# Dilated-window attention and HGRN2 layer: the d=4 and d=1 bands cut to their occupied quarters, the first loads spread over two issuing engines, output block 0 moved up

## The chip, the cores and the metric

The kernel runs on one Trainium2 chip, on 8 cores, each of which computes one of the 8 batch elements by itself, with no exchange between cores. The metric is device time in microseconds (us) of the slowest core.

Engines are named as in the profile: PE (TensorE, with PEld for its weight loads), DVE (VectorE), ACT (ScalarE), POOL (GpSimd), SP (SyncE, which here only issues DMAs; SPq and ACTq are rows in which SP and ACT issue one).

## The reference, cut to what matters

One layer on x of 4096 tokens by 1024 features per core: an RMS norm, one projection to 4096 columns, then two branches whose gated results are concatenated, projected, added to x and normed.

```python
DILATED_PATTERNS = ((128, 1), (512, 4), (2048, 16))   # (window, dilation)
...
q, k, v = 8 heads of 64, partial rotary on q and k
for (w, d) in DILATED_PATTERNS:
    # query t attends t, t-d, ..., t-w: on each of the d residue sequences
    # a causal band of width 128, in blocks of 128 queries
    dist = ATTN_BLOCK + qi - kj
    band = (dist >= 0) & (dist <= span)            # span = 128
num = sum(wts[i] * outs[i]);  den = sum(wts[i] * denominator[i])
attn = num / den ; y_attn = head_rmsnorm(attn) * silu(ag)
y_hgrn = head_rmsnorm(hgrn2(hq, hf, hi)) * silu(hg)      # 4 heads, chunks of 64
x = x + concat(y_attn, y_hgrn) @ w_out ; return rmsnorm(x)
```

A block of 128 queries therefore needs two blocks of 128 keys, its own (below the diagonal) and the one before (above it). Seen in quarters of 64 by 64, the 256 x 128 rectangle has two that are empty: the later keys of the own block against the earlier queries, and the earlier keys of the block before against the later queries.

## The kernel before, in words

Three stages follow one another on each core. **The projection stage** (functions ending in `_p`) makes 8 rounds of 512 tokens; each round does 32 projections of 8 matmuls on PE with the HGRN2 recurrence woven between, and queries, keys, values and gates go out to scratch memory in HBM. **The attention stage** (`_b`) reads them back. **The output stage** (`_c`) makes 32 blocks of 16 matmuls of 512 columns (`out_products`), adds x and norms.

The attention stage is 8 *stretches* s: two heads (pair c = s mod 4) over one half b of the sequence (b=0 in stretches 0 to 3, b=1 in 4 to 7). Each stretch is a list of *units* (`units`, the order written out there), and a unit is: scores on PE into one of two PSUM tiles `psc` (`scores`, L1471), one exp on ACT over both heads (`unit`, L1532), a mask, and four units later (`LAG`) the products with the values on PE into `pO` (`values`, L1502). Masks of the `a`, `p4` and `d4` units are made on POOL by `affine_select` (L1640 to L1655), those of `d1` and `p1` on DVE by a product with `msk` (L1579).

- A stretch with b=0 has 4 `a` units (d=16) and then 4 *blocks* of 512 queries, each with two `d4` and two `d1` units: 20 units. With b=1 there are 8 `a` units (d=16 has keys in front too), a `p4` and a `p1` unit (keys that lie ahead of the half), and the 4 blocks: 26 units.
- A `d4` or `d1` unit takes two key blocks of 128 and multiplies each with 256 queries (its own block and the next), so it makes 4 matmuls of 256 columns (two heads, in the two halves of PE's rows) and an exp of 128 x 1024. The part of the next block is kept in `P4`/`P1` until that block's values.
- At the end of a block DVE adds `pO` and the d=16 part (L1596), ACT squares it (L1541), PE sums over the head with the value columns' denominator weighted in (L1514, L1515), ACT takes ln and exp (L1547, L1551), and DVE scales and gates (L1607, L1615). These follow the block's last unit by 4, 6, 8 and 10 units. DVE also takes each d=16 group out of PSUM (L1589).
- PE, ACT and DVE run one program each in a fixed order. PE and ACT go through units in pairs: two scores, then two values of four units before. PE can be two scores ahead of ACT, since `psc` has two tiles.

SP issues the loads of the next stretch once the previous one is through (`sp_b`). The first stretch's are issued by ACT inside the last projection round: `first_keys_queries` (keys, queries, four loads of V4) after the first queries' eviction, `first_values` (the mask table AM, V16, V1) after the last keys' eviction. Output block 0 stands on PE ahead of the last of the 32 sums (`norm_sums(31)`), blocks 1 to 31 behind it.

## Time and profile before

| | us |
|---|---|
| median of 3 runs | 950.44 |
| lowest and highest of them | 948.53, 1019.93 |
| the profiled execution, its own time | 950.82 |
| its span on the slowest core (core 1), first to last instruction | 949.2 |
| spans of the 8 cores | 941.6 to 949.2 |
| PE busy / ACT / DVE / POOL, core 1 | 845.3 / 608.8 / 594.6 / 433.4 |

The profile is of one execution; all rows are of core 1, whose time starts at its first instruction. 950.82 lies 1.6 us above the span and 0.4 us above the median. "Busy" is the union of an engine's instructions; a matmul's end is modelled, so each row of matmuls ends some 0.2 us after the last of them began. PEclk is the granted TensorE clock, 1.00 for 2.4 GHz and 0.5 for 1.2 GHz.

### The profile page before, as it was taken

What the parts mean: (1) busy time and instruction counts of PE and PEld (TensorE: products, weight loads), DVE (VectorE), ACT (ScalarE), POOL (GpSimd) and SP (SyncE); (2) the same over time, 40 slices, a digit from 0 to 9 for tenths busy, and PEclk for the clock granted to TensorE, in tenths of its full rate; (3) what the DMA queues carried; (4) which work ended last, traced back from release to release, by engine and by line L of the source; (5) the groups of instructions that cost most, each with busy time, mean ns of one, the idle gap of its engine ahead of it and who ended that gap; (6) DMA issues with size and microseconds to landing.
All of it is one profiled execution on the core that took longest, in us unless ns stands there. A gap on an engine that the chain in (4) does not pass through costs nothing.

```text
span 949.2 us, 20336 instructions; the slowest of 8 cores (941.6 to 949.2 us)
## 1 busy us (share of the span) xinstructions
PE 845.3 (89%) x5792; PEld 455.0 (48%) x5792; DVE 594.6 (63%) x888; ACT 608.8 (64%) x966; POOL 433.4 (46%) x474
## 2 busy tenths in 40 slices
PE   2779999999999999999999887787798888799996
PEld 1234445445445444454454444554465566544443
DVE  5256466376476465664751623888876777787776
ACT  3436567457466565674674556988889889854444
POOL 5214435545356257156352464664686686500000
PEclk9989999999999999999999997988999999999999
DMA  8995512414215114125121456567785662589994
GB/s 180 172 199 144 156 62 88 141 40 139 78 57 173 40 67 159 42 72 163 36 73 61 119 160 173 98 152 159 204 206 157 173 186 60 195 275 301 331 334 184
DMA packets 126874, 137.85 MB, mean 145 GB/s; under 512 B 67120, under 2 KB 108848, under 8 KB 126256
## 3 DMA queue, kind: packets, MB, share of 16 engines
q1 hardware_dynamic: 106528, 107.85, 37.6%
q0 software_dynamic: 10112, 12.58, 8.5%
q10 hardware_dynamic: 10128, 16.12, 5.7%
q8 instruction: 52, 0.85, 0.4%
q14 instruction: 54, 0.44, 0.2%
HBM read 104.55 MB, written 42.47 MB: 155 GB/s over the span
## 4 chain that ended last, share of the span: by engine, by line
PE 59%; DVE 12%; ACT 10%; issue 10%; DMA 6%; ACTq 1%; POOL 1%; DVEq 1%; SPq 0%; POOLq 0%
PE pp L473 25%; PE pO L1502 7%; PE pc L1449 6%; PE pc L1451 6%; PE pp L471 5%; DMA W_aq<-w_in 4%; PE psc L1471 4%; DVE CUM L912 4%; ACT P L1532 4%; ACT Pa L1532 1%; PE ptr L497 1%; ACT E L733 1%; DVE accF L1596 1%; DVE Y1b L1607 1%; DMA v_scr<-vst 1%
## 5 line engine op out<-in xcount | busy, mean ns | idle before, releaser
L1532 ACT ACTIVATE P<-psc 128x1024 bf16<-128x1024 f32 (+2 forms) x128 | 114.8, 957 | 17.2 <-PE psc L1471 17.0
L1067 POOL TENSOR_TENSOR qdec<-QS,E 128x512 bf16<-128x512 f32 x32 | 46.7, 1459 | 153.2 <-ACT E L736 114.0
L1471 PE MATMUL psc<-qTb,kTb 64*128 64x128 bf16 (+1 forms) x936 | 82.3, 290 | 25.9 <-ACT P L1532 15.4
L904 DVE CAST Vt<-pp 128x512 bf16<-128x512 f32 x32 | 21.4, 688 | 109.3 <-PE pp L471 108.9
L1502 PE MATMUL pO<-P,V 128*128 128x128 bf16 (+1 forms) x752 | 77.7, 250 | 11.2 <-ACT LNRb L1547 4.5
L1059 POOL TENSOR_SCALAR stB<-stS,gt 128x128 bf16<-128x128 f32 x96 | 56.2, 600 | 59.8 <-DVE stS L966 59.8
L1653 POOL TENSOR_SCALAR_AFFINE_SELECT P<-P 128x512 bf16<-128x512 bf16 x64 | 54.8, 861 | 61.9 <-ACT P L1532 61.9
L1075 POOL TENSOR_TENSOR yh<-Y,SG 128x512 bf16<-128x512 f32 x32 | 50.2, 1598 | 58.0 <-ACT SG L668 58.0
L1471 PEld LDWEIGHTS psc<-qTb,kTb 64*128 64x128 bf16 x936 | 43.3, 125 | 56.3 <-issue 51.1
L1502 PEld LDWEIGHTS pO<-P,V 128*128 128x128 bf16 x752 | 54.5, 105 | 32.8 <-issue 29.3
L473 PE MATMUL pp<-hnT,W_aq 128*128 128x512 bf16 x256 | 61.8, 391 | 4.9 <-DMA W_aq<-w_in 4.9
L1449 PE MATMUL pc<-WO,yT 128*128 128x512 bf16 x256 | 65.7, 379 | 0.0
L1451 PE MATMUL pc<-WO,yhl 128*128 128x512 bf16 x256 | 65.7, 379 | 0.0
L1709 ACT ACTIVATE junkc<-zt 128x1024 bf16<-128x1024 f32 x32 | 33.9, 1059 | 46.3 <-DVE zt L1735 46.3
L1579 DVE TENSOR_TENSOR P<-P,msk 128x1024 bf16<-128x1024 bf16 x64 | 48.0, 755 | 21.5 <-ACT P L1532 21.4
L1607 DVE SCALAR_TENSOR_TENSOR Y1b<-accF,CST,Rrb 64x512 f32<-64x512 f32 x64 | 59.5, 929 | 2.8 <-ACT Rrb L1551 1.8
L473 PE MATMUL pp<-hnT,W_ak 128*128 128x512 bf16 x256 | 60.5, 379 | 0.0
L471 PE MATMUL pp<-W_av,hnT 128*128 128x512 bf16 x256 | 60.5, 379 | 0.0
L471 PE MATMUL pp<-W_V,hnT 128*128 128x512 bf16 x256 | 58.2, 386 | 2.2 <-DMA W_V<-w_in 2.2
L1589 DVE COPY acc<-pO 128x1024 f32<-128x1024 f32 x32 | 38.8, 1219 | 33.9 <-PE pO L1502 33.9
L864 DVE SCALAR_TENSOR_TENSOR hn<-xt 128x1024 bf16<-128x1024 f32 x28 | 46.3, 1653 | 21.8 <-PE ptr L497 15.4
L1735 DVE TENSOR_TENSOR zt<-pc,zt 128x512 f32<-128x512 f32 x64 | 43.5, 687 | 25.9 <-PE pc L1451 25.9
(154 smaller groups left out, 1910.2 us busy)
## 6 DMA issues: line engine op xcount, KB each, us to landing
zt<-x SPq DMA_DIRECT2D x32, 512.0 KB, 9.9
out<-zt SPq DMA_DIRECT2D x32, 512.0 KB, 9.6
xt<-x ACTq DMA_DIRECT2D x24, 512.0 KB, 5.3
V<-v_scr SPq DMA_DIRECT2D x14, 768.0 KB, 8.1
v_scr<-vst SPq DMA_DIRECT2D x32, 192.0 KB, 1.9
qk_scr<-qst SPq DMA_DIRECT2D x32, 128.0 KB, 1.8
qk_scr<-kst SPq DMA_DIRECT2D x32, 128.0 KB, 1.9
yh_scr<-yh SPq DMA_DIRECT2D x32, 128.0 KB, 4.3
```

Of the source, the lines that this page charges most:

```text
L471: ins = e.matmul(out=pp[b][:], lhsT=act[:, dc, u * 128:(u + 1) * 128], rhs=W[k][:, dc, :], start=(dc == 0), stop=(dc == 7))
L473: ins = e.matmul(out=pp[b][:], lhsT=W[k][:, dc, u * 128:(u + 1) * 128], rhs=act[:, dc, :], start=(dc == 0), stop=(dc == 7))
L1059: e.tensor_scalar(out=stB[i % 2][:, c, :], in0=src, scalar1=gt[:, h, c:c + 1], scalar2=None, op0=ALU.mult).then_inc(s_stB, 1)
L1075: e.tensor_tensor(out=yh[h][:], in0=Y1[h][:], in1=SG[:, h, :], op=ALU.mult).then_inc(s_yh, 1)
L1449: e.matmul(out=bank_c(n, dh)[:], lhsT=yT[:, c, n * 128:(n + 1) * 128], rhs=WO[:, c, cols], start=(c == 0), stop=False)
L1451: ins = e.matmul(out=bank_c(n, dh)[:], lhsT=yhl[st][:, h, j:512:4], rhs=WO[:, 4 + h, cols], start=False, stop=(h == 3))
L1471: ins = e.matmul(out=like(t[:, hh, col:col + w], qs[1]), lhsT=kTb[s % 2][hp, ks], rhs=query_ap(qTb[s % 2], hh * 64, *qs), start=True, stop ...
L1502: ins = e.matmul(out=out, lhsT=vb[:, hh * 64:hh * 64 + 128], rhs=like(prob(gp)[:, hh, col:col + w], dims), start=g in opens and n_ == 0, s ...
L1532: e.activation(out=cols_of(prob(g)[:], g), in_=cols_of(psc[ring_of_unit[g] % 2][:], g), func=AF.Exp, scale=0.125).then_inc(s_exp, 1)
L1579: e.tensor_tensor(out=t, in0=t, in1=m, op=ALU.mult).then_inc(s_mskD, 1)
L1607: e.scalar_tensor_tensor(out=Y1b[hp, :], in0=accF[n % 2][hp, hh, :], scalar=CST[hp, C_AW + c:C_AW + c + 1], in1=Rrb[hp, :], op0=ALU.mult, ...
L1653: ins = e.affine_select(out=same, in_=same, pattern=[[0, 2], [0, 2], [1, 128]], compare_op=ALU.is_ge, fill=0.0, base=0, channel_multiplier=-1)
```

## The change

**Units.** A block of 512 queries now has three units instead of four:

- `A4` and `A1` (d=4 and d=1): for each of the four query blocks the 128 keys that straddle its start, 64 before and 64 after: 8 matmuls of 128 columns, all 128 queries against all 128 keys.
- `B`: the two quarters that are left of each of the eight query blocks (four of d=4, four of d=1): the earlier 64 queries with the 64 keys further back (into PSUM partitions 64 to 127), the later 64 queries with the last 64 own keys (partitions 0 to 63). That is 32 matmuls of 64 x 64 x 64 columns side by side in one PSUM tile, and one exp of 128 x 1024.
- `p4` and `p1` are gone, since a unit reaches its front keys itself. A stretch has 16 units (b=0) or 20 (b=1) instead of 20 or 26. The first block of a sequence makes its straddling units in two halves of rows.
- Values: `A4` and `A1` make 8 products of 128 columns each; `B` makes 32 of 64 columns, each over all 128 rows, from two masked copies of its exps: `PL` (DVE, a product with `mskB`) and `PH` (POOL, two selects that write another tile). POOL masks `A4` in two selects, DVE masks `A1`.
- The value tiles V4 and V1 start 64 positions earlier: V4 comes in 4 loads and a small one, V1 in one and a small one; their rows ahead of the sequence are set to zero by POOL.

**Order.** PE and ACT go unit by unit instead of by pairs: scores of unit g, values of unit g-4. The square, sum and scale of a block follow its last unit by 5, 6 and 7 units (the eviction by 4, as before).

**First loads.** SP issues keys and queries of stretch 0 at the head of its last round, ahead of the stores of the queries. ACT issues V4 in five pieces, V16, V1 in two and AM one at a time between its own instructions of that round.

**Output block 0** stands ahead of the sum 30 instead of 31.

The exps and squares of ACT, the evictions, scales and gates of DVE, and the 31 other output blocks stay as they are. Core of the diff:

```diff
         units = []
         for s in range(8):
             b, c = divmod(s, 4)
-            for n in range(4 if b == 0 else 8):
-                units.append((s, "a", n, 0))
-            if b:
-                units.append((s, "p4", 4, 0))
-                units.append((s, "p1", 4, 0))
+            for n in H4:
+                if b:
+                    units.append((s, "p", 2 * n))
+                    units.append((s, "p", 2 * n + 1))
+                else:
+                    units.append((s, "a", n))
             for st in range(4 * b, 4 * b + 4):
-                for kind in ("d4", "d1"):
-                    for k in range(2):
-                        units.append((s, kind, st, k))
+                for kind in ("A4", "B", "A1"):
+                    units.append((s, kind, st))
...
+        def parts_of(g):
+            res = []
+            for i, (d, r, j) in enumerate(blocks_of(g)):
+                if halves(g):
+                    res.append((d, r, j, LOW, 64 * i, 1))
+                    if j:
+                        res.append((d, r, j, HIGH, 64 * i, 0))
...
-        ADD_LAG, SQ_LAG, SUM_LAG, Y_LAG = LAG, LAG + 2, LAG + 4, LAG + 6
+        ADD_LAG, SQ_LAG, SUM_LAG, Y_LAG = LAG, LAG + 1, LAG + 2, LAG + 3
...
+                for d, r, j, rows, col, half in parts_of(g):
+                    ks = keys(d, r, first_key(d, j, rows, half), rows.stop - rows.start)
+                    first, dims = queries(d, r, j, half)
+                    w = 64 if half in (0, 1) else 128
                     for hh in range(2):
                         hp = slice(hh * 64, (hh + 1) * 64)
-                        ins = e.matmul(out=like(t[:, hh, col:col + w], qs[1]), lhsT=kTb[s % 2][hp, ks], rhs=query_ap(qTb[s % 2], hh * 64, *qs), start=True, stop=True)
+                        ins = e.matmul(out=like(t[rows, hh, col:col + w], dims), lhsT=kTb[s % 2][hp, ks], rhs=query_ap(qTb[s % 2], hh * 64, first, dims), start=True, stop=True)
...
             def norm_sums(n):
-                if n == NSUM - 1:
+                if n == NSUM - 2:
                     out_products(e, 0)
...
-            for step in range(0, NSTEP, 2):
-                for g in pair(step):
-                    scores(g)
-                for g in (step - LAG, step - LAG + 1):
-                    if 0 <= g < NU and has_values(g):
-                        values(g)
-                    if g == step - LAG:
-                        for n in pair_sums_at(step, SUM_LAG):
-                            norm_sums(n)
+            for step in range(NSTEP):
+                if step < NU:
+                    scores(step)
+                if 0 <= step - LAG < NU:
+                    values(step - LAG)
+                for n in sums_at(step, SUM_LAG):
+                    norm_sums(n)
...
+                elif kind == "B":
+                    for k, pattern in enumerate(([[0, 2], [0, 4], [-1, 64]], [[0, 2], [0, 4], [-1, 4], [-4, 16]])):
...
+                        ins = e.affine_select(out=dst, in_=src, pattern=pattern, compare_op=ALU.is_ge, fill=0.0, base=-64, channel_multiplier=1)
```

PE's row of work in a block of stretch 1, before (`psc<-` are scores, `pO<-` values; P_0, P_2, P_4 hold d=4, P_1, P_3, P_5 d=1; a row ends in its output's columns and count):

```order
L1471 MATMUL psc<-qTb,kTb 128x256 x8
L1502 MATMUL pO<-P_2,V_1 128x128 x2
L1502 MATMUL pO<-P_4,V_1 128x128 x2
L1502 MATMUL pO<-P_2,V_1 128x128 x2
L1502 MATMUL pO<-P_4,V_1 128x128 x2
L1502 MATMUL pO<-P_3,V_1 128x128 x2
L1502 MATMUL pO<-P_5,V_1 128x128 x2
L1502 MATMUL pO<-P_3,V_1 128x128 x2
L1502 MATMUL pO<-P_5,V_1 128x128 x2
L1471 MATMUL psc<-qTb,kTb 128x256 x8
```

and now (PA tiles hold A4 and A1, PL and PH the two masked copies of B; the PL and PH rows go on alternating to 32 products):

```order
L1504 MATMUL psc<-qTb,kTb 128x128 x8
L1536 MATMUL pO<-PA_1,V_1 128x4x32 x8
L1504 MATMUL psc<-qTb,kTb 64x64 x32
L1536 MATMUL pO<-PA_2,V_1 128x128 x8
L1504 MATMUL psc<-qTb,kTb 128x128 x8
L1536 MATMUL pO<-PL,V_1 128x64 x2
L1536 MATMUL pO<-PH,V_1 128x64 x2
L1536 MATMUL pO<-PL,V_1 128x64 x2
L1536 MATMUL pO<-PH,V_1 128x64 x2
```

Two scores, two values has become one and one, and the 32 products of 64 x 64 with the 32 of 64 columns are new forms.

ACT's program in the last projection round, before (`E` and `gt` are the decays, `kT` the transposed keys that PE waits for, `qst` the queries' eviction):

```order
L689 ACTIVATE qst<-pp 128x512
L1335 DMA kTb<-qk_scr 128x2048
L1336 DMA qTb<-qk_scr 128x2048
L1348 DMA V_0<-v_scr 128x4x192 x4
L733 ACTIVATE E_1<-CUM,lnA 128x512
L736 ACTIVATE E_1<-CUM 128x512
L741 ACTIVATE gt<-ga 128x4
L748 ACTIVATE kT<-ptr 128x512
```

and now:

```order
L702 ACTIVATE qst<-pp 128x512
L742 ACTIVATE E_1<-CUM,lnA 128x512
L745 ACTIVATE E_1<-CUM 128x512
L750 ACTIVATE gt<-ga 128x4
L757 ACTIVATE kT<-ptr 128x512
L702 ACTIVATE qst<-pp 128x512
L1364 DMA V_0<-v_scr 128x4x192
L735 ACTIVATE CUM<-TH,lbB,lbA 128x512
L757 ACTIVATE kT<-ptr 128x512
```

Six DMAs in a row have left the place ahead of `kT`; the first of the V4 pieces stands behind it.

PE's program at the end of the attention stage, before (`pc` is an output block, `wsum` a block's sum):

```order
L1502 MATMUL pO<-P_3,V_1 128x4x32 x2
L1449 MATMUL pc<-WO,yT 128x512 x4
L1451 MATMUL pc<-WO,yhl 128x512 x4
L1449 MATMUL pc<-WO,yT 128x512 x4
L1451 MATMUL pc<-WO,yhl 128x512 x4
L1514 MATMUL psc<-SQA,wsum 64x512
L1515 MATMUL psc<-SQA,wsum 64x512
```

and now:

```order
L1479 MATMUL pc<-WO,yT 128x512 x4
L1481 MATMUL pc<-WO,yhl 128x512 x4
L1479 MATMUL pc<-WO,yT 128x512 x4
L1481 MATMUL pc<-WO,yhl 128x512 x4
L1548 MATMUL pO<-SQA,wsum 64x512
L1549 MATMUL pO<-SQA,wsum 64x512
L1536 MATMUL pO<-PA_1,V_1 128x4x32 x8
L1548 MATMUL psc<-SQA,wsum 64x512
L1549 MATMUL psc<-SQA,wsum 64x512
```

The last values and the last sum now stand next to each other, with nothing of an output block between.

## Rows read from the trace of the kernel before

**Rows 1.** Busy time by stage: projection, attention, output (columns as in the header row)

```profile
core 1: us, PE busy (x) PEld busy (x) DVE busy (x) ACT busy (x) POOL busy (x), PEclk, DMA share, GB/s
0.00:570.00 570.00, 519.68 (x3096) 256.51 (x3097) 310.76 (x564) 324.96 (x555) 270.05 (x274) 0.99 0.41 109
570.00:831.00 261.00, 214.80 (x2186) 144.88 (x2185) 198.74 (x221) 227.92 (x279) 163.32 (x200) 0.91 0.63 160
831.00:950.00 119.00, 110.82 (x514) 53.62 (x512) 85.11 (x104) 55.96 (x133) 0.00 (x0) 0.99 0.86 284
```

**Rows 2.** The same view: stretch 1 (d=16, then blocks), stretch 6 (d=16, then blocks)

```profile
631.23:637.11 5.88, 4.96 (x58) 3.31 (x57) 5.50 (x6) 5.73 (x9) 4.73 (x4) 1.00 0.52 101
637.11:661.31 24.20, 18.61 (x177) 11.85 (x174) 20.47 (x23) 20.43 (x26) 12.66 (x16) 0.86 0.71 165
760.05:774.15 14.10, 13.10 (x143) 9.69 (x140) 10.04 (x12) 12.84 (x17) 12.38 (x17) 1.00 0.55 163
774.15:794.31 20.16, 16.71 (x178) 11.14 (x177) 15.51 (x19) 18.05 (x22) 11.36 (x15) 0.92 0.64 161
```

**Rows 3.** Timeline of ACT in stretch 1: start, length, instruction, idle before it

```profile
633.04 1.07 ACT L1541 ACTIVATE SQA<-accF 128x1024 bf16<-128x1024 f32 x1
633.99 1.94 ACT L1532 ACTIVATE Pa<-psc 128x1024 bf16<-128x1024 f32 x2
635.79 0.63 ACT L1547 ACTIVATE LNRb<-pO 128x512 f32<-128x512 f32 x1
636.57 0.63 ACT L1551 ACTIVATE Rrb<-LNRb 128x512 f32<-128x512 f32 x1
637.11 1.92 ACT L1532 ACTIVATE P<-psc 128x1024 bf16<-128x1024 f32 x2
...
651.57 1.06 ACT L1541 ACTIVATE SQA<-accF 128x1024 bf16<-128x1024 f32 x1 [2.19 <-DVE accF L1596]
```

**Rows 4.** Timeline of PE, single rows from several places: forms and their lengths

```profile
536.65 0.31 PE L516 MATMUL pa<-qdec,kinv 128*64 128x64 bf16 x4
536.90 0.29 PE L519 MATMUL pa<-qdec,kinv 128*128 128x64 bf16 x4
...
577.74 0.68 PE L1471 MATMUL psc<-qTb,kTb 64*128 64x128 bf16 x8 [0.23 <-ACT Pa L1532]
...
641.14 0.38 PE L1514 MATMUL psc<-SQA,wsum 128*64 128x512 bf16 x1 [0.54 <-ACT P L1532]
641.14 0.40 PE L1515 MATMUL psc<-SQA,wsum 128*64 128x512 bf16 x1
...
785.70 0.39 PE L1471 MATMUL psc<-qTb,kTb 64*128 64x256 bf16 x4 [0.52 <-ACT P L1532]
...
787.56 0.30 PE L1471 MATMUL psc<-qTb,kTb 64*128 64x128 bf16 x4
...
789.18 1.05 PE L1502 MATMUL pO<-P,V 128*128 128x128 bf16 x16 [0.40 <-ACT LNRb L1547]
```

**Rows 5.** The page's costliest groups, one row: POOL's first select of a d=4 unit

```profile
L1653 POOL TENSOR_SCALAR_AFFINE_SELECT P<-P 128x512 bf16<-128x512 bf16 x64 | 54.8, 861 | 61.9 <-ACT P L1532 61.9
```

**Rows 6.** Timeline of ACT, its DMA issues and PE in the last projection round

```profile
525.92 2.58 ACTq L1348 DMA_DIRECT2D V<-v_scr  x4
...
528.66 0.72 ACT L733 ACTIVATE E<-CUM,lnA 128x512 f32<-128x512 f32 x1 [4.03 <-DMA qk_scr<-qst]
...
530.62 0.58 PE L506 MATMUL ptr<-identb,kinv 128*128 128x128 bf16 x4 [3.07 <-ACT kT L748]
...
545.65 2.24 ACTq L1353 DMA_DIRECT2D V<-v_scr  x1
...
548.88 0.28 PE L516 MATMUL pa<-qdec,kinv 128*64 128x64 bf16 x4 [1.87 <-ACT LNR L762]
```

**Rows 7.** Timeline of DVE, ACT and PE at the end of the attention stage

```profile
831.37 1.22 DVE L1596 TENSOR_TENSOR accF<-pO,acc 128x1024 f32<-128x1024 f32 x1
...
832.74 1.06 ACT L1541 ACTIVATE SQA<-accF 128x1024 bf16<-128x1024 f32 x1 [0.77 <-DVE accF L1596]
...
834.26 0.40 PE L1514 MATMUL psc<-SQA,wsum 128*64 128x512 bf16 x1
```

459 lines of the change are left out of this document (245 added, 214 removed).

## The prediction

> **What bounds the kernel now.** I read the windows by stage first. The attention stage holds 261 us, and in it no engine is full: PE 214.8 busy, ACT 227.9, DVE 198.7, POOL 163.3 [rows 1]. The projection stage has PE at 519.7 of 570 and the output stage at 110.8 of 119, so both are PE's; the change touches the former in its last round alone and the latter in one place.
>
> The windows of single stretches then show what each half of the stage is made of [rows 2]. A stretch with b=0 takes 5.88 + 24.20 = 30.1 us: ACT 26.2, DVE 26.0, PE 23.6, POOL 17.4. One with b=1 takes 14.10 + 20.16 = 34.3: ACT 30.9, PE 29.8, DVE 25.6, POOL 23.7. ACT leads in both, but closely, by 0.2 us over DVE in the one and by 1.1 over PE in the other. That is the key to this forecast: work taken from ACT is worth only what the next engine leaves. The clock in the block parts is 0.86 and 0.92, and 1.00 in the d=16 parts, where PE is busier (13.10 of 14.10): part of PE's busy time is work at 1.2 GHz, which a fuller PE may win back.
>
> The timeline of ACT gives its prices: start to start, 1.80 us for two exps, so 0.90 each; square 0.95, ln 0.78, exp to the next unit 0.54 [rows 3]. So a block costs ACT 2.27 us beside its units. One wait there is for DVE, 2.19 us.
>
> **ACT's part.** A b=0 stretch had 16 units in its blocks, of which the last block's had 512, 512 and 768 columns; 12 full ones take their place. That is 2816 columns fewer, 2.75 units, 2.5 us. With b=1 `p4` and `p1` go too (1280 columns): 4.0 units, 3.6 us. ACT comes to 26.2 - 2.5 = 23.7 and 30.9 - 3.6 = 27.3. Were ACT the only bound, 4 x 2.5 + 4 x 3.6 = 24 us would go.
>
> **DVE's part.** It masks 64 full tiles as before (the B copy goes to another tile, same shape), and evicts, scales and gates what it did: 26.0 and about 25.5 stay. This is the floor of a b=0 stretch.
>
> **PE's part.** Forms and lengths [rows 4]: four scores of 256 columns 0.39 us, four of 128 columns 0.30, 16 value products 1.05, so 0.055 each with some 0.2 for the last one's end, of which a following form waits for about 0.15. Before, a block was two pairs of scores (0.56 each, two units back to back), two pairs of values of 2048 columns (0.98 each) and a sum (0.36): 3.4 us. Now:
> - A4 and A1 scores: 0.30 + two more pairs at 0.055 = 0.41 each, less the overlap 0.34; values 7 x 0.055 + 0.15 = 0.54 each. Together 1.8.
> - B values, 32 of 64 columns: the trace has four such, 128 rows, in 0.29, so (0.29 - 0.19)/3 = 0.032 apart. 31 x 0.032 + 0.15 = 1.1.
> - B scores, 64 x 64 tiles: not in the trace. Products with 64 weight columns come 0.04 or less apart ((0.31 - 0.20)/3), and two column halves run at once: the two sums begin at the same 641.14 and take 0.38 and 0.40 together. Below: four tiles at once, 8 groups 0.032 apart, 0.4 us. Above, as far as these rows go: one after another, 1.2. I take 0.63, two at a time, since pairs are what the rows show.
> - The sum, 0.36.
>
> That makes 3.9 us, +0.45 per block (from +0.2 to +1.0). Losing the pairs adds one switch for scores and one for values to every two d=16 units, 0.2 us: +0.4 with b=0, +0.8 with b=1, where p4 and p1 give back 0.5. PE: 23.6 + 1.8 + 0.4 = 25.8 and 29.8 + 1.8 + 0.3 = 31.9. Its cold share: a mean clock of 0.86 over 24.2 us is 6.8 us at half speed, 0.92 over 20.2 is 3.2 us, so up to 3.4 and 1.6 us of that come back if the gaps close. I count half of it with b=1: 31.1.
>
> **POOL's part.** Selects go from 196 to 208, at 0.86 us on average [rows 5]: +10 us over the stage, 17 to 19 us in a b=0 stretch and about 25 in a b=1 one. Beside 28 and 32 that hides, and between an exp and its values lie four units, now of 1.6 us and more each. If it doesn't hide it is a rival below.
>
> **A stretch after.** b=0: DVE 26.0, PE 25.8, ACT 23.7. Before, 3.9 us lay between the fullest engine and the stretch; with two engines close and more time per unit between exp and values I take 1.7: 27.7, so 2.4 less. b=1: PE 31.1 + 0.7 = 31.8, so 2.5 less; little is added, as PE in order is then the chain. Stretch 0, which starts with waits, gets 1.2. Sum: 3 x 2.4 + 1.2 + 4 x 2.5 = 18.4 us.
>
> The Trainium skill (SBUF — State Buffer, on the shared port pair) says that a VectorE instruction with two SBUF inputs or in a 2-port mode and a GpSimd one exclude each other for their whole length. Its sign here would be selects that differ in length by DVE's doing, and the group's mean of 861 ns beside an undisturbed length is all that this row tells. By that rule the denser schedule would lengthen both engines, which is the third rival below.
>
> **First loads.** Before, ACT issues six DMAs in a row; the four of V4 alone are 2.58 us, it is 4.03 us late for the decays, and PE waits 3.07 us for kT. The second row of issues (V1 alone 2.24) costs PE 1.87 us at the clock of its norm [rows 6]. Now keys and queries are SP's, which waits there for PE's V projections, and has nothing queued but the queries' stores, whose data come later. Each V4 piece costs ACT 0.65 us (2.58/4), and ACT is busy for 325 of the stage's 570 us [rows 1], so a piece finds room. V1's 2.24 us stay in one piece, now behind the third square, where PE has two projections and an output to do before it needs the fourth. All hidden would be 4.9 us; nothing, 0. I take 3.5, as later V1 traffic meets the last stores.
>
> **The end.** Before, output block 0 (3.5 us on PE, 110.8 over 32 [rows 1]) covered the last block's eviction, 1.22 us from 831.37, and square, after which the last sum came at 834.26 with no wait [rows 7]. Now the last sum stands right behind the last values, so PE waits for eviction and square, 1.1 + 1.1, while block 0 fills an earlier wait that a full PE may not have. +1.5, between 0 and +2.5.
>
> POOL's four memsets and the two edge loads are small and lie beside the last gates and the previous stretch; I price them at 0, at most +0.5.
>
> **Sum.** -18.4 - 3.5 + 1.5 = -20.4 us. The profiled execution took 950.8 (0.4 above the median): 930.4.
>
> **Rivals.**
> 1. *Four tiles at once and a warm PE.* B scores take 0.4 us and the cold share goes: PE 29.4 with b=1, so a stretch is 30.1 (-4.2), and b=0 comes to 27.0 (-3.1). 4 x 4.2 + 3 x 3.1 + 1.5 = 27.6, with the other terms 29.6 less: 921. For it: two halves already run together. Against: every other pair of engines is then within 3 us.
> 2. *One tile after another.* B scores 1.2 us: +0.57 per block, 2.3 a stretch. b=1: 34.1, nothing gained; b=0 on PE 28.1 + 1 = 29.1, -1.0. Then -0.8 - 3.0 - 0.5 - 2.0 = -6: 944.
> 3. *DVE and POOL in each other's way.* DVE's 26 us rise with the density by 1 us (it was busy 86% of a b=0 stretch and would be 94%), b=0 gives 1.2 and b=1 1.5: -3.6 - 0.6 - 6 - 2 = -12: 939.
> 4. *Slower: strided or narrow weight loads set the pace.* Eight scores of 128 columns in a d=16 unit take 0.68, not 0.41: a pair every 0.11 us, twice the columns' time. If B's 32 products each wait 0.055, the unit takes 1.95, +1.3 per block: b=1 31.1 + 5.3 + 0.7 = 37.1 (+2.8), b=0 31 (+0.9). 4 x 2.8 + 3 x 0.9 + 0.5 - 2 = +12: 963. It decides from a B score unit of about 1.4 us. Against it: the form with 64 weight columns, 0.04 apart.
>
> The Trainium skill (TensorEngine Tiling (Array Packing), Restrictions and Gotchas) says that column tiling switches fast weight loading off; it is a reason for rival 4, and by it alone the sum would be that rival's. The row of the 64-column products bears it out only weakly, since they follow each other as closely as those with 128 weight columns do.
>
> **How the numbers follow.** Forecast 0.44, rival 1 0.16, rival 2 0.17, rival 3 0.16, rival 4 0.07. About 2% (19 us, below 931.5) is what a measurement of this kernel tells from no change. The forecast lies just beyond it, so 0.55 of it counts as faster (0.24), all of rival 1 (0.16), a quarter of rival 2 (0.04) and a third of rival 3 (0.06): faster 0.50. Slower by over 2% (969 and more) is the far part of rival 4: 0.04. Within: 0.46. The range 917 to 946 reaches from rival 1 to rival 2.
>
> **What would show it.** Right: 144 exps; b=0 stretches of 27 to 28.5 us with DVE over 92% busy, b=1 ones of 31 to 32.5 with PE over 93%; no 3 us wait for kT; a clock above 0.92 and 0.95; a wait of 2 us before the last sum. Wrong: a B score unit far from 0.7 us, ACT still the fullest, value loads that a stretch waits for, or PE's rows cold through the blocks.

## The result and the profile after

| | before | after |
|---|---|---|
| median, us | 950.43 | 947.03 |
| ratio, with its 95% interval | | 0.9961 (0.9945 to 0.9977) |
| the profiled execution, own time | 950.82 | 942.51 |
| spans of its 8 cores | 941.6 to 949.2 | 929.8 to 941.0 |
| mean core / slowest core, span, mean over several runs | 945.5 / 950.4 | 938.8 / 945.4 |

The change gives 0.4%, 3.7 us by the ratio, of the 20.4 that were forecast: within 2% of no change. In some executions one die or both showed a lower clock and took longer; ratios and means leave these out. The core spans of before in the last row come from the runs beside the experiments below, whose time was 952.0 us in the mean, 1.5 more than in the comparison itself (950.5). So of the 6.7 us that the mean core seems to gain some 5 are the change's. The spread of the cores is read within one set of runs: the slowest lay 4.8 us above the mean before and lies 6.6 us above it now. The profiled execution of after is a lucky one, 4.5 us below its median, so I compare it with before by stretches and not by its total.

Windows of after, core 3: the three stages, then stretch 2 and stretch 6 (d=16 part, blocks), which answer to [rows 1, 2]:

```profile
core 3: us, PE busy (x) PEld busy (x) DVE busy (x) ACT busy (x) POOL busy (x), PEclk, DMA share, GB/s
0.00:570.00 570.00, 522.94 (x3120) 258.84 (x3120) 316.34 (x566) 326.97 (x558) 272.62 (x278) 0.99 0.43 110
570.00:822.00 252.00, 209.18 (x3852) 159.29 (x3852) 212.32 (x217) 202.75 (x236) 194.90 (x212) 0.95 0.66 169
822.00:941.00 119.00, 108.74 (x510) 53.18 (x508) 84.80 (x103) 56.22 (x133) 0.00 (x0) 0.98 0.85 284
626.35:632.70 6.35, 5.36 (x96) 4.00 (x90) 6.15 (x6) 5.81 (x8) 4.89 (x5) 1.00 0.69 103
632.70:656.31 23.61, 17.58 (x358) 13.58 (x356) 20.97 (x23) 17.80 (x23) 17.07 (x17) 0.93 0.66 170
750.50:763.60 13.10, 11.51 (x148) 8.35 (x144) 11.99 (x13) 11.74 (x16) 11.98 (x15) 1.00 0.55 152
763.60:781.51 17.91, 16.48 (x380) 13.15 (x377) 15.34 (x17) 15.77 (x19) 16.06 (x19) 1.00 0.82 207
```

The b=1 stretch has gone from 34.3 to 31.0 us, with all four engines near 28 busy. The b=0 stretch stands at 30.0 as before, although ACT has lost its 2.6 us (23.6) and PE is at 22.9. In its d=16 part DVE is busy for 6.15 of 6.35 us.

Timeline of PE, single rows, and one row of the page's groups, which answer to [rows 4, 5]: B's 32 score products take 0.56 us, and POOL's two selects of a B unit have a mean of 1082 ns, where the first select of a d=4 unit had 861.

```profile
640.46 0.56 PE L1504 MATMUL psc<-qTb,kTb 64*64 64x64 bf16 x32
641.03 0.61 PE L1536 MATMUL pO<-PA,V 128*128 128x128 bf16 x8
...
L1690 POOL TENSOR_SCALAR_AFFINE_SELECT PH<-PX 128x512 bf16<-128x512 bf16 x64 | 67.8, 1082 | 1.8 <-ACT PX L1570 1.7
```

These are two forms, and half of the difference is the form: with no DVE instruction beside them B's two selects take 0.66 and 0.86 us, the old one 0.63. The rest is what they meet. The two selects of an A4 unit, which replace the old ones in kind, are no longer than those were (843 and 868 ns in the mean of all cores, against 866 and 803).

**Where it went, by stretch.** A stretch runs from its first exp to the next one's. Means of the eight cores of each profiled execution, us:

| part | before | after | change | forecast |
|---|---|---|---|---|
| last projection round | 72.1 | 69.8 | -2.3 | -3.5 |
| stretch 0 | 25.7 | 24.3 | -1.4 | -1.2 |
| stretches 1 to 3, each | 29.9 | 30.6 | +2.1 in all | -7.2 in all |
| stretches 4 to 6, and the d=16 part of 7 | 34.0 each | 31.8 each | -7.2 in all | -8 to -9 |
| blocks of stretch 7, output stage | 140.4 | 144.9 | +4.4 | about 0 |

The sum is -4.4. The rest of the mean core's gain lies ahead of the last round, which starts 4 us earlier in this profile of after (497.3 against 501.4); nothing was changed there, other profiles of kernels with this code start it at 497 to 501, and why is open. Two lines carry the miss, then: the b=0 stretches, 9.3 us short, and the end, over 4 short. The rest is some 1 us each in the last round and in the b=1 stretches.

**A stop with no semaphore.** Timeline of PE at 610 and 806 us, and windows around the first:

```profile
610.62 0.19 PE L1536 MATMUL pO<-PL,V 128*128 128x64 bf16 x1
...
613.72 0.21 PE L1536 MATMUL pO<-PL,V 128*128 128x64 bf16 x1 [2.90 <-issue]
...
806.93 0.77 PE L1536 MATMUL pO<-PA,V 128*128 128x128 bf16 x7 [3.29 <-issue]
```

```profile
606.00:611.00 5.00, 4.33 (x87) 3.46 (x88) 4.97 (x7) 2.82 (x4) 2.10 (x3) 1.00 0.97 222
611.00:614.00 3.00, 0.28 (x6) 0.28 (x6) 2.83 (x4) 0.51 (x1) 2.46 (x3) 0.76 0.95 212
```

PE stands still for 2.9 us between two products of one row of 32, for which nothing but PE's own program order counts. "issue" says that it waited for no event. I count the gaps over 0.3 us inside one unit's products that no semaphore explains: before has none on any core; after has 7.6 us per core in stretches 1 to 7 (5.5 to 10.8), by stretch 2.8, 0.7, 0.4, 0, 1.2, 0.2 and 2.4. Stretch 0 has them too, 1.0 us in the mean, on six of the eight cores; they are not in the sums that follow. They sit at the same product of the program on several cores, and the DMA engines are over 94% busy around them (value loads at 611, x tiles at 806). The page's queue rows, before and after, show what grew:

```profile
q8 instruction: 52, 0.85, 0.4%
```

```profile
q8 instruction: 65, 1.06, 0.4%
```

These are packets of 16 KB (1.06 MB by 65). PE's recorded products went from 5,792 to 7,480 in the kernel, and 13 more pieces of program are fetched, all in the attention stage. In the trace's DMA records (their time base set by the last record of the core), all 34 stops of this kind over 0.6 us on seven of the cores, stretch 0 included, end 0.6 to 1.0 us after the end of such a packet. On core 5, whose base lies elsewhere, its six have one distance as well (4.2 to 4.4 us). So I read them as PE waiting for its next piece of program. The experiments test that.

**The transition into a b=0 stretch.** Timeline of DVE, with the PE row that waits for it:

```profile
632.31 1.21 DVE L1634 TENSOR_TENSOR accF<-pO,acc 128x1024 f32<-128x1024 f32 x1
633.45 2.17 DVE L1645 SCALAR_TENSOR_TENSOR Y1b<-accF,CST,Rrb 64x512 f32<-64x512 f32 x2
635.79 0.88 DVE L1653 TENSOR_TENSOR yT<-Y1b,sgl 128x512 bf16<-128x512 f32 x1 [0.17 <-DVE Y1b L1645]
636.60 2.34 DVE L1627 COPY acc<-pO 128x1024 f32<-128x1024 f32 x2
...
638.17 1.03 PE L1536 MATMUL pO<-Pa,V 128*128 128x128 bf16 x8 [1.86 <-POOL PH L1690]
...
649.42 0.38 PE L1548 MATMUL pO<-SQA,wsum 128*64 128x512 bf16 x1 [1.90 <-ACT SQA L1579]
```

The values of the third d=16 unit need the `pO` tile that the first one filled. Its eviction (the first of the two copies from 636.60) stands on DVE behind the eviction, scale and gate of the stretch before, and ends at 637.8; PE goes on at 638.17. The row names POOL, the last event that the profile saw, and this is one of the places where the engine named is not the one to blame, as an experiment below shows. The wait is there on all cores, 1.8 us in the mean of stretches 1 to 3. Before, PE had a wait for an eviction here too, 1.2 us once per stretch, but at the first values of a block. The waits for the square, like that at 649.42, come to 2.0 us in a b=0 stretch; before it was one of 1.6, so they are hardly new.

**The last round and the end.** Timeline of ACT, its DMA issues and PE in the last round, answering to [rows 6], and of PE at the end, answering to [rows 7]:

```profile
538.37 0.55 ACTq L1357 DMA_DIRECT2D V<-v_scr  x1
...
547.56 0.60 ACT L712 ACTIVATE vst<-pp 128x512 bf16<-128x512 f32 x1 [5.60 <-DMA v_scr<-vst]
547.73 0.38 ACTq L1377 DMA_DIRECT2D V<-v_scr  x1
...
548.90 0.59 PE L563 MATMUL pa<-SQ,onesb 128*128 128x512 bf16 x1 [4.65 <-ACT SQ L764]
```

```profile
822.50 0.62 PE L1536 MATMUL pO<-PA,V 128*128 128x128 bf16 x8
825.94 0.38 PE L1548 MATMUL psc<-SQA,wsum 128*64 128x512 bf16 x1 [2.82 <-ACT SQA L1579]
...
826.38 1.02 PE L1479 MATMUL pc<-WO,yT 128*128 128x512 bf16 x4
```

The waits of 3.07 and 1.87 us of before are gone, and V1's issue costs 0.38 instead of 2.24. In their place ACT waits 5.6 us for a free `vst` tile, whose store has not landed, and PE 4.65 (1.29 before) for ACT. At the end PE waits 2.82 us for the last square, and block 1 begins 10.5 us after the last exp; before it was 7.2.

### The profile page after: what moved, and what is told of

Its sections match the earlier page's. It is cut to its first block, busy times and chain, and to the rows that moved or that the text cites. A ratio compares the mean times of both kernels' runs of the same rounds, so it can differ in the third digit from the quotient of the medians.

```text
span 941.0 us, 23739 instructions; the slowest of 8 cores (929.8 to 941.0 us)
## 1 busy us (share of the span) xinstructions
PE 840.9 (89%) x7480; PEld 471.3 (50%) x7480; DVE 613.5 (65%) x886; ACT 585.9 (62%) x926; POOL 467.5 (50%) x490
## 3 DMA queue, kind: packets, MB, share of 16 engines
q8 instruction: 65, 1.06, 0.4%
## 4 chain that ended last, share of the span: by engine, by line
PE 57%; DVE 12%; issue 11%; ACT 9%; DMA 7%; POOL 1%; DVEq 1%; ACTq 0%; SPq 0%; POOLq 0%
PE pp L486 25%; PE pO L1536 6%; PE pc L1479 6%; PE pc L1481 6%; PE pp L484 5%; DMA W_ak<-w_in 4%; DVE CUM L935 4%; PE psc L1504 4%; ACT Pa L1570 2%; DMA v_scr<-vst 2%; ACT PA L1570 1%; PE ptr L510 1%; DVE accF L1634 1%; ACT E L742 1%; ACT SQA L1579 1%
## 5 line engine op out<-in xcount | busy, mean ns | idle before, releaser
L1504 PE MATMUL psc<-qTb,kTb 64*64 64x64 bf16 (+2 forms) x1920 | 79.7, 236 | 15.8 <-ACT Pa L1570 7.1
L1570 ACT ACTIVATE PA<-psc 128x1024 bf16<-128x1024 f32 x64 | 65.2, 1019 | 18.8 <-PE psc L1504 18.2
L1504 PEld LDWEIGHTS psc<-qTb,kTb 64*64 64x64 bf16 (+1 forms) x1920 | 52.7, 129 | 42.2 <-issue 37.1
L1690 POOL TENSOR_SCALAR_AFFINE_SELECT PH<-PX 128x512 bf16<-128x512 bf16 x64 | 67.8, 1082 | 1.8 <-ACT PX L1570 1.7
L486 PE MATMUL pp<-hnT,W_G 128*128 128x512 bf16 x256 | 62.3, 394 | 0.0
L486 PE MATMUL pp<-hnT,W_aq 128*128 128x512 bf16 x256 | 59.2, 379 | 1.4 <-DVE Vt L927 0.7
L486 PE MATMUL pp<-hnT,W_ag 128*128 128x512 bf16 x256 | 58.8, 379 | 0.0
L1536 PE MATMUL pO<-Pa,V 128*128 128x128 bf16 x384 | 51.8, 317 | 6.7 <-POOL PH L1690 5.4
L486 PE MATMUL pp<-hnT,W_Q 128*128 128x512 bf16 x256 | 57.4, 383 | 0.0
```

Source lines behind the costliest of these rows:

```text
L486: ins = e.matmul(out=pp[b][:], lhsT=W[k][:, dc, u * 128:(u + 1) * 128], rhs=act[:, dc, :], start=(dc == 0), stop=(dc == 7))
L1504: ins = e.matmul(out=like(t[rows, hh, col:col + w], dims), lhsT=kTb[s % 2][hp, ks], rhs=query_ap(qTb[s % 2], hh * 64, first, dims), start= ...
L1536: ins = e.matmul(out=out, lhsT=vb, rhs=like(t[:, hh, col:col + w], dims), start=g in opens and i == 0, stop=g in closes and i + 1 == len(t ...
L1570: e.activation(out=cols_of(exps[g][:], g), in_=cols_of(psc[ring_of_unit[g] % 2][:], g), func=AF.Exp, scale=0.125).then_inc(s_exp, 1)
L1690: ins = e.affine_select(out=dst, in_=src, pattern=pattern, compare_op=ALU.is_ge, fill=0.0, base=-64, channel_multiplier=1)
```

## The experiments

Each kernel ran beside the kernel before on the same chip. "Stops" are PE's stops without a semaphore in stretches 1 to 7, in us per core, and "b=0" is the length of a b=0 stretch that has none. Ratios are to the kernel before, with 95% intervals; the changed kernel itself has 0.9961 (0.9945 to 0.9977), stops of 7.6, and 30.1 for b=0. Its interval reaches 0.16% to either side, about 1.5 us, so a ratio within some 0.002 of it tells no difference in time; there the lengths of the stretches speak.

**1. Output block 0 back.**

```diff
-                if n == NSUM - 2:
+                if n == NSUM - 1:
                     out_products(e, 0)
```

> The changed kernel with output block 0 back ahead of the last sum (31), nothing else. From the last exp to the end it now takes 125.8 us (mean of the 8 cores of the profiled execution) against 121.8 before. Theory A (the moved block uncovers the last eviction and square): this comes back to about 122.5, 3 us less, and no wait of 2 us stands before the last sum; the total is 2 to 4 us under the changed kernel's. Rival (the longer tail comes from the new units' order, whose last scores, masks and values end later after the last exp): the stretch stays at 125 or more and the total within 1 us.

Ratio 0.995 (0.9928 to 0.9972): no difference that the runs can tell. From the last exp on the profile is 1.1 us shorter (124.7 against 125.8), while this execution drew more stops (11.4 us per core). The place of block 0 is worth 1 to 2 us at most, as forecast, less than the 3 of theory A, and explains neither miss.

**2. Longer lags for square, sum and scale.**

```diff
-        ADD_LAG, SQ_LAG, SUM_LAG, Y_LAG = LAG, LAG + 1, LAG + 2, LAG + 3
+        ADD_LAG, SQ_LAG, SUM_LAG, Y_LAG = LAG, LAG + 2, LAG + 3, LAG + 4
```

> The changed kernel with square, sum and scale 6, 7 and 8 units behind a block's last unit instead of 5, 6 and 7. In b=0 stretches the blocks take 24.1 us as before the change although ACT lost 2.5 us of work. Theory L (the shorter lags make PE wait for the square, in all 10.7 us at the sum's first matmul, and ACT for the eviction, 9.2): b=0 blocks fall to 22.5 or less and the attention stage by 6 us or more. Rival M (the masks on DVE and POOL, longer through each other, set the pace): b=0 stays within 0.5 us of 24.1 and the total within 1.5 us; the wait moves to other places.

Ratio 1.0019 (0.9988 to 1.0049), slower than the changed kernel. The blocks get 0.5 us shorter in a b=0 stretch (24.1 to 23.6), but its d=16 part goes from 6.4 to 7.8 us and that of b=1 from 13.3 to 14.9: what is late in the blocks is paid in the next stretch, where the `pO` tile that holds a sum is needed again. More room for the square is not the cure.

**3 and 4. Masks cut short**, each alone: the kernel leaves out DVE's A1 mask but for 16 of 1024 columns, or POOL's A4 selects but for one of eight parts.

```diff
+                w = slice(0, 1024) if units[g][1] == "B" else slice(0, 16)
-                e.tensor_tensor(out=o[:].rearrange("p h q -> p (h q)"), ...
+                e.tensor_tensor(out=o[:].rearrange("p h q -> p (h q)")[:, w], ...
```

```diff
-                        near, far = t[:, :, 0:64], t[:, :, 64:128]
+                        near, far = t[:, 0:1, 0:64], t[:, 0:1, 64:128]
...
```

> The changed kernel with DVE's mask of the A1 units on 16 of 1024 columns (the rest of A1's exps goes to the values unmasked). DVE loses about 0.85 us per block, 3.4 per stretch. Rival M: the b=0 blocks fall by about as much, from 24.1 to 21 or 21.5. Theory L: they fall by less than 1 us. The b=1 ones, which PE sets, by less than 0.7.

> The changed kernel with POOL's two selects of the A4 units on one of their eight parts each (seven eighths of A4's exps go on unmasked). POOL loses some 1.4 us per block. If POOL is what holds the b=0 blocks, they fall by 2 us or more; if DVE alone does, only as far as DVE's own instructions get shorter (about 0.1 us each in those that met a select), 0.5 to 1 us; if the lags do, under 0.5.

942.51 and 944.34 us, one run each. The shortest b=0 stretches come to 28.4 us in the one and to 28.3 in the other, 1.7 us less each; both lie between what the theories gave. Windows of a b=0 stretch without stops: the changed kernel (core 0), the short DVE mask (core 6), the short selects (core 7).

```profile
625.57:655.64 30.07, 24.27 (x452) 18.43 (x446) 26.81 (x28) 23.80 (x29) 21.34 (x22) 0.89 0.67 155
```

```profile
648.62:676.80 28.18, 23.11 (x452) 17.70 (x446) 25.48 (x29) 23.52 (x29) 20.38 (x22) 0.94 0.82 210
```

```profile
617.08:645.40 28.32, 23.12 (x452) 17.75 (x448) 25.99 (x28) 23.64 (x29) 15.71 (x21) 0.94 0.70 168
```

The cut mask still takes 0.45 us of its 0.96, so DVE is busy for 1.3 us less, and not for the 3.4 that were expected (b=0 stretches, mean of all cores: 27.4 to 26.1). POOL is busy for 4.6 us less in the other (21.0 to 16.4), and DVE for 1.4 less with it (27.4 to 26.0), although nothing of DVE's work was taken. POOL is never full, and yet lightening it helps as much. With POOL's selects cut, DVE's masks take 827 ns in the mean instead of 916, its scales 908 instead of 969 and its gates 886 instead of 935 (core 3, attention stage). So POOL's effect can go through DVE as a whole: it shortens DVE's busy time by as much as the cut mask does, and the stretch by as much.

**5. Both at once.**

> Left out: both of the earlier cuts at once, the A1 mask on 16 of its 1024 columns and the A4 selects on one of eight parts. Each alone brought the shortest b=0 stretches to 28.3 or 28.4 us from 30.1. Theory D with the two engines lengthening each other (the cut on POOL works by making DVE's instructions shorter): the two gains overlap, the shortest b=0 stretch comes to 26.5 to 27.5. If they were two separate floors that both have to go, they add up or more: 26 or less. If a third thing holds it (PE's order and the two psc tiles), it stays at 28.

939.54 us; the shortest b=0 stretches are 26.8 to 27.2 us, 3.1 below 30.1 where the two gains add up to 3.5. They overlap by little. It does not tell cleanly: the first theory's interval holds the value, and so nearly does a plain sum. DVE's busy time goes with it, 27.4 to 24.0 in the mean. What stands is that masks on these two engines hold b=0, and not PE's order with its two `psc` tiles alone.

**6. Value loads of four stretches cut to one block each.**

```diff
+                nr = 1 if s in (2, 3, 6, 7) else 16
-                e.dma_start(out=V16[:, :, j, :], ...
+                e.dma_start(out=V16[:, 0:nr, j, :], ...
...
+            if part < 4 and s in (2, 3, 6, 7):
+                e.dma_start(out=t[:, part, 2:3, :], in_=v_rows(c, 4, part, 320, 1)).then_inc(s_V4[s % 2], 16)
+                return
...
```

The products of these stretches use what an earlier load left.

> Left out: V4, V1 and V16 of stretches 2, 3, 6 and 7 load one block each instead of all (their products use old values); the loads made during stretches 0, 3 and 4 stay whole, and so do the loads of x and yh in stretch 7. Theory F (PE stands still in the middle of a run of products, waiting for no semaphore, because its next piece of program, a 16 KB fetch, arrives late behind the value loads): the stops near 611 and 643 us (stretches 1 and 2) and 741 us (stretch 5) are gone, those of stretch 3 (674 us) and of stretch 7 (804 us) stay. 5 to 6 us of stops go, and 3 to 6 us of the time: 941 to 944 us. Rival P (the stops come from the rate at which PE uses its program, whatever the DMA engines carry): the stops stay at the same instructions, and the time stays within 1.5 us of the changed kernel.

Ratio 0.9934 (0.991 to 0.9958), 945.34 us. In the stretches whose loads are cut, the stops fall from 2.8, 0.7 and 1.2 us (stretches 1, 2 and 5) to 0.9, 0.3 and 0.3; where the loads are whole they stay (0.9 in stretch 3, 2.5 in stretch 7). So traffic makes the stops, and the rival that nothing but PE's own rate counts is out. The time moved by 2.5 us, less than the 3 to 6 expected: on b=0 the stretch is as long without stops (30.4) as with them (30.7), since it is held by other engines; on b=1 a stop costs its whole length (stretch 5: 31.2 us here with stops under 0.9, 34.2 in the changed kernel's cores with 2 to 2.6). The interval of this ratio overlaps that of the changed kernel, so the stops and the stretches show the effect, not the time.

**7. The kernel before in more, smaller products.** Same arithmetic, no 64 x 64 tile.

```diff
+                    if w == 256 and units[g][1] in ("d4", "d1"):
+                        for i in range(2):
+                            split.append((ks, (qs[0] + i * qs[1][0][0], qs[1][1:]), col + 128 * i, 128))
...
+                    two = 2 if dd == 4 else 1
```

> The kernel before with the same arithmetic in more instructions: scores of 256 columns of d4 and d1 units as two of 128, d=4 value products of 128 columns as two of 64. PE's program in a block grows by about a half, as in the changed kernel, and no 64 x 64 tile is used. Theory F: stops of 1 to 3 us without a semaphore appear within runs of products beside the value loads (before has none over 0.5 us), and the stage gets 3 to 8 us longer. Rival T (the stops belong to the 64 x 64 tiles or to the new waits): no such stop, and the stage changes by under 2 us.

Timeline of PE, core 3:

```profile
707.57 1.66 PE L1513 MATMUL pO<-P,V 128*128 128x64 bf16 x29 [1.57 <-issue]
...
778.74 0.34 PE L1478 MATMUL psc<-qTb,kTb 64*128 64x128 bf16 x6 [2.63 <-issue]
```

The stops appear in the old kernel: 2.9 us per core, with the old order, waits and tiles. They belong to the number of instructions, as theory F says; the 16 KB packets of this kernel are 59, where before has 52 and the changed kernel 65, and its 14 stops over 0.6 us end 0.6 to 1.0 us after one of them. The time did not follow: 948.71 us, and the stage is as long as before, since ACT holds that kernel and PE catches up. The 3 to 8 us expected were wrong.

**8. The loads spread.** V4's pieces between the next units, V1 behind the d=16 part, the six x tiles one per unit at the end of stretch 7.

```diff
+                    for part in range(5):
+                        e.wait_ge(s_pv, g0 + 2 + part // 2)
+                        load_v4_part(e, s + 1, part)
...
                     load_v16(e, s + 1)
+                    e.wait_ge(s_pv, last_a[s] + 5)
+                    load_v1(e, s + 1)
...
+                if s == 7:
+                    for n in range(NZ0):
+                        e.wait_ge(s_pv, NU - 8 + n)
+                        load_x(e, n)
```

> The changed kernel with the same loads, spread: V4's pieces of the next stretch are issued between its units, V1 after its d=16 part, and the six x tiles one per unit at the end of stretch 7. Theory F: the DMA engines are no longer full for 10 us at a stretch, a fetch waits less; stops of 8.6 us per core in the mean fall to 2 to 4 us, and the time falls by 3 to 6 us, to 941 to 944. Rival P: nothing changes, 947 plus or minus 1.5. Third possibility: loads that come later are waited for in the next stretch (PE waits for V4 or V1), and the time rises by 1 to 3 us.

Ratio 0.9901 (0.987 to 0.9931), 943.05 us. Stretch 7's stops go (2.4 to 0.2) and it comes to 30.0 us on most cores. Stretches 1 and 5 keep theirs (3.4 and 1.5). The time came as theory F had it, but the stops did not: 6.4 us are left, not 2 to 4.

**9. The x tiles alone.**

```diff
-                    for n in range(NZ0):
-                        load_x(e, n)
...
+                if s == 7:
+                    for n in range(NZ0):
+                        e.wait_ge(s_pv, NU - 8 + n)
+                        load_x(e, n)
```

> The changed kernel with one edit of the run with spread loads alone: the six x tiles (512 KB each) of the output stage are issued one per unit in the last eight units, instead of all together at the start of stretch 7's second part. Theory F: the stops of 2.4 us in stretch 7 go, stretch 7 comes from 32.4 to about 30.2 us, and the time falls by 1.5 to 3 us, the others staying: 944 to 945.5. If the gain of the run with spread loads (943) came from its value loads, this one stays at 947.

Windows of core 3 from 800 to 806 us, the changed kernel and this one:

```profile
800.00:806.00 6.00, 3.64 (x117) 2.97 (x105) 5.23 (x6) 4.93 (x5) 5.94 (x7) 1.00 0.98 352
```

```profile
800.00:806.00 6.00, 6.00 (x127) 4.79 (x125) 5.06 (x5) 4.93 (x5) 5.93 (x8) 1.00 0.65 199
```

With the DMA share at 0.65 instead of 0.98 PE runs through. Stretch 7 falls from 32.4 to 30.1 us in the mean, its stops from 2.4 to 0.1. The time, 946.66 us, ratio 0.9949 (0.9929 to 0.9969), shows 1.1 of it, less than the intervals can tell; stretches 1 and 5 drew more stops in the profiled execution (3.0 and 1.8). Beside experiment 8 the mean core is 1.5 us longer (937.7 against 936.2) and the slowest 4.3 (944.8 against 940.5), with about the same stops. So most of that kernel's lead is cores lying closer together, and why they do is open.

**10. Loads in pieces of some 200 KB, one per unit over the whole stretch.**

```diff
+                    for i, load in enumerate(todo):
+                        u = g0 + i * span // len(todo)
+                        if u:
+                            e.wait_ge(s_pv, u)
+                        load()
...
```

> The changed kernel with the next stretch's loads cut to pieces of some 200 KB (V16 in four or eight, V1 in five) and issued one per unit over the whole stretch, and the x tiles one per unit as in the run with spread loads. Theory F: DMA engines no longer full for 10 us, so a program fetch is never late by more than a piece; stops fall from 7.6 us per core to under 2.5, stretches 5 and 7 come to 31.1 and 30.0 us, and the time to 939 to 943. Rival: PE's program reader asks for the next piece too late in runs of short products, whatever the loads: stops in stretches 1 and 5 stay at 3 and 1.5 us, and the time is that of the run with spread loads, 943.

Ratio 1.0065 (1.004 to 1.0089), slower than before. Stops rise to 9.7 us, most in stretches 1 (4.5) and 5 (2.5), and stretch 4, 6 us longer than in the changed kernel, has a wait of its own, its V16 being late (core 3):

```profile
693.87 1.87 PE L1569 MATMUL pO<-Pa,V 128*128 128x128 bf16 x8 [4.64 <-DMA V<-v_scr]
```

Both of its expectations were wrong. Traffic makes a fetch late, but thin traffic for long is no better than thick traffic for short: the value loads move rows of 384 bytes, and every piece of program then meets some. What it is in those loads that a fetch waits for stays open.

**11. ACT takes the d=16 evictions of groups 1 and 3 in b=0**, in place of DVE.

```diff
+        by_act = {8 * s + n for s in range(4) for n in (1, 3)}
...
+                    e.activation(out=acc[:, :, G % 8 * 512:G % 8 * 512 + 512], in_=pO[G % 2][:], func=AF.Copy).then_inc(s_evA, 1)
```

> The changed kernel with two of the four d=16 evictions of every b=0 stretch (groups 1 and 3) made by ACT instead of DVE: DVE loses 2.4 us of a stretch, ACT, idle for 6 us of it, gains 2. Theory D (in a b=0 stretch DVE is the floor: about 27 us of work in its own fixed order plus what the order costs, so PE's waits for the eviction and the square are DVE's): the undisturbed b=0 stretch falls from 30.1 us by 1.2 to 2.4 us, four stretches together 5 to 9 us, the time to 938 to 942. Rival L (the length is set by the latency from an exp over its mask to the values, four units apart, and not by DVE's load): under 0.5 us per stretch, the time within 2 us of 947.

Ratio 0.9947 (0.993 to 0.9963). The undisturbed b=0 stretch is 29.7 us: 0.4 less for two evictions of 1.2 us taken off DVE, whose busy time falls by 1.5 (27.4 to 25.9). That is what rival L had, and a cut mask gave 1.7 us for less, so it matters which of its instructions DVE is rid of.

**12. All four of them.**

```diff
-        by_act = {8 * s + n for s in range(4) for n in (1, 3)}
+        by_act = {8 * s + n for s in range(4) for n in H4}
```

> The changed kernel with all four d=16 evictions of every b=0 stretch made by ACT. With groups 1 and 3 alone the undisturbed b=0 stretch fell only from 30.1 to 29.7 us, and the wait of 1.9 us before the third d=16 values stayed. If that wait is for the eviction of group 0, queued on DVE behind scale and gate of a past block (DVE's order), it goes now and the undisturbed stretch falls to 28 to 28.8 us, 4 to 7 us in all. If the chain exp, mask, values, eviction, square, sum holds it whatever engine evicts, the wait moves elsewhere and the stretch stays above 29.3.

Ratio 0.9929 (0.9902 to 0.9957), 945.39 us. The undisturbed b=0 stretch falls to 27.9 to 28.2 us, and the wait of 1.8 us before the third d=16 values is gone: on no core is more than 0.6 left before any of the d=16 values. Timeline of PE and POOL, core 5:

```profile
628.77 1.05 PE L1544 MATMUL pO<-Pa,V 128*128 128x128 bf16 x8
...
628.36 2.01 POOL L1706 TENSOR_SCALAR_AFFINE_SELECT PH<-PX 128x512 bf16<-128x512 bf16 x2 [0.55 <-ACT PX L1578]
```

The third values begin while the selects still run whose counterpart (`PH`, L1690 in the changed kernel) was named as their releaser. So POOL was not it. Windows of a stretch of 29.0 us, 1.4 of them a stop (core 5), and of one without stops (core 0):

```profile
core 5: us, PE busy (x) PEld busy (x) DVE busy (x) ACT busy (x) POOL busy (x), PEclk, DMA share, GB/s
617.72:646.72 29.00, 22.20 (x452) 16.80 (x446) 23.36 (x26) 26.77 (x34) 20.46 (x22) 1.00 0.73 162
```

```profile
616.91:644.82 27.91, 22.29 (x453) 16.92 (x448) 22.51 (x25) 26.85 (x34) 20.08 (x20) 1.00 0.70 167
```

The clock is 1.00, DVE has 23.4 and 22.5, and ACT 26.8: ACT is the fullest again, busy for 96% of the second one. For this wait it is DVE's order that counts, an eviction behind scale and gate, more than its sum: it stayed at 1.8 us with groups 1 and 3 moved and with the mask cut, and went with groups 0 and 2. A kernel with only groups 0 and 2 on ACT, which would have the load of experiment 11, was not run. With the tiles ready, the next stops on the fetch show through.

**13. The first V16 load behind the last value tile's eviction**, and V1's with it, right behind.

```diff
                 values_a(st, 0)
-                if not more:
-                    first_values(5)
...
+                values_a(st, 3)
                 if not more:
+                    first_values(5)
                     first_values(6)
-                values_a(st, 3)
```

> The changed kernel with the first V16 load issued behind the last value tile's eviction instead of ahead of the second one. Theory S (the load of 768 KB holds up SP's value stores, whose landing rose from 1.9 to 5.7 us, so ACT waits 5.6 us for a free vst tile and PE 4.7 us for ACT): both waits go, the last round gets 1 to 2.5 us shorter, 945 to 946. Rival: the wait moves to the first d=16 values, which then have V16 late, and nothing is gained.

Ratio 0.9955 (0.9937 to 0.9973): nothing. The wait for `vst` is gone, so the load did hold up the stores; but V1's issue, now right behind V16's, is dear again, 1.84 us, and PE waits for that instead. Timeline of PE:

```profile
551.07 0.38 PE L563 MATMUL pa<-SQ,onesb 128*128 128x512 bf16 x1 [1.73 <-ACT LNR L771]
```

The last round is 69.5 us against 69.8. The wait moved to neither place that I had named.

**14. The kernel before with the new first loads alone.**

```diff
+                if not more:
+                    first_values(0)
                 log_f(st, 3)
                 keys_t(st, 1)
                 queries_a(st, 2)
+                if not more:
+                    first_values(1)
...
```

> The kernel before with the first loads' change alone (keys and queries issued by SP, V4 in four pieces, V16, V1 and AM by ACT between its own instructions). If the part of the last projection round is independent of the rest, the time falls by what that round gave in the changed kernel's profile, 2.3 us (0.5 to 3.5): about 948 against 950.4. If the forecast of 3.5 was right and the shortfall lies in the later stretches, the fall is 3 to 4 us; if the new wait for the last stores takes it back in most cores, 0 to 1.

949.28 and 947.40 us, against a median of 951.9 beside them: about 3.6 less. The last round is 69.2 us against 72.1. Two runs give no interval; they agree with the forecast of 3.5.

**15. The changed kernel with its first loads undone.**

> The changed kernel with the first loads as before the change (keys, queries and V4 in a row by ACT ahead of the decays, V16 and V1 behind the last keys), AM alone staying late. The last round gets 1 to 3 us longer. If the attention stage and the end together gave next to nothing, as the stretches of the profile say (mean core: -1.4 in stretch 0, +2.1 in 1 to 3, -7.2 in the b=1 ones, +4.4 at the end, so -2.1), the time comes to 949 to 951, ratio 0.998 to 1.000. If the first loads gave nothing, it stays at 947.

956.79 us, ratio 1.0062 (1.0034 to 1.0089), outside both expectations. The last round takes 78.6 us, 6.5 more than before. Timeline of ACT's DMA issues there:

```profile
523.41 4.83 ACTq L1348 DMA_DIRECT2D V<-v_scr  x4
528.27 2.97 ACTq L1350 DMA_DIRECT2D V<-v_scr  x1
...
550.79 3.23 ACTq L1363 DMA_DIRECT2D V<-v_scr  x1
```

The two small edge loads of the new value tiles (24 and 96 KB), which I had priced at nothing, take 2.97 and 3.23 us to issue at the end of a row of loads, and the four V4 pieces 4.83 instead of 2.58. So the two parts of the change are not independent: the new tiles make the old place of the loads dearer, and the new place saves 9 to 10 us of the changed kernel's time. Behind the last round the stretches of this profile sum to 0.4 us more than before (mean core), where the changed kernel's sum to 2.1 less: the attention stage and the end together give next to nothing to the time, as said, though the last round was not what I had expected.

**16 and 17. What helped, together.** All four evictions by ACT with the x tiles later and V16 behind the stores; and the same evictions with the spread loads.

> The three edits together. If they are independent: 947 less 4 to 7, less 1.5 to 3, less 1 to 2 us, so 936 to 940. If ACT's evictions give nothing (above 29.3 us per b=0 stretch), 942 to 944.

> The changed kernel with the spread loads (ratio 0.990 alone) and all four d=16 evictions of a b=0 stretch by ACT (0.993 alone; the changed kernel itself 0.996). If the gains add: 0.987, about 939 us against 951.6, b=0 stretches near 28.8 us and stretch 7 near 30.2. If the slowest core is set by stops that stay in stretches 1 and 5, it stays at 0.990, about 942.

943.24 us, ratio 0.9906 (0.9886 to 0.9926), and 942.02 us, ratio 0.9897 (0.987 to 0.9924). The last is the fastest kernel here, 0.6% below the changed one and 1.0% below before. The first falls short of the 936 to 940 expected. For the mean core the gains nearly add: it takes 933.8 us, where the spread loads alone have 936.2, the evictions alone 935.9 and the changed kernel 938.8 (this last from the comparison itself, where the kernel before was 1.5 us faster than beside the experiments, so the single gains may be larger and add less well). The slowest core does not follow (median of the runs compared 941.8 us, with the spread loads alone 941.9), as the stops (8.1 us per core) remain in stretches 1 to 3 and 5.

## Why the prediction was wrong, point by point

- **ACT's term** (2.5 and 3.6 us less per stretch, to 23.7 and 27.3) held: 23.6 and 27.5. So did the reading that ACT's work is worth only what the next engine leaves.
- **PE's term** was too high: 25.8 and 31.1 were forecast, 22.9 and 28.0 came. B's scores take 0.56 us, between two tiles at a time (0.63, as I took) and four (0.4), and of the share at half clock, which the b=0 term left in, most came back: the clock of the block parts went from 0.86 to 0.93 and from 0.92 to 1.00. Rivals 2 and 4 ended there; no weight load sets a pace of 1.2 us or more.
- **The b=1 stretch** (31.8 forecast) came out at 31.1 undisturbed, and 31.8 in the mean with its stops. This step was right in size, and by luck: PE's 31.1 and a cover of 0.7 make the same sum as the 28.0 and 3 that came. With PE at 28.0 and 0.7 on top the stretch would have been 28.7.
- **The b=0 stretch** is the first step that failed: "DVE 26.0, PE 25.8 ... I take 1.7: 27.7". Two things were missing in it. DVE's floor was a sum, and its order was not read: at the start of a stretch the first d=16 eviction stands behind scale and gate of the last blocks, and with ACT and PE faster they wait there (experiments 11 and 12: 0.4 us for half of the load, 2 us once the first eviction is out of that queue). And the floor itself moved to 27.1 us, as rival 3 had it, with DVE's instructions longer beside a denser POOL: its masks of 1024 columns take 917 ns where they took 787, its scales 961 where they took 927 (mean of all cores), and experiment 4 takes 1.4 us off DVE by lightening POOL alone. The cover of 3.9 us between the fullest engine and the stretch did not shrink to 1.7; it is still 3.
- **POOL's part** was mis-sized: 17 to 19 and about 25 us forecast, 22.0 and 28.0 measured. The price of 0.86 us per select was an average of the old forms in a less dense schedule; B's are longer in themselves, 0.66 and 0.86 us where the old one takes 0.63 undisturbed, and the mean of all selects is 0.95. "Beside 28 and 32 that hides" is refuted by experiment 4.
- **The end** is the second step that failed. +1.5 was forecast; the last blocks and the output stage give +4.4, and block 1 alone begins 3.3 us later behind the last exp than before (10.5 us against 7.2). The wait for the last square is 2.8 instead of 2.2. Experiments 8 and 9 take 2.2 us of stops out of stretch 7, but what lies behind its last exp is 0.8 us longer there, so this part keeps +3. Block 0's place is worth what was forecast (experiment 1). What makes the rest is not shown.
- **PE's program** had no term at all. The working counted the new products by time and never as instructions: 3,852 recorded in the attention stage where there were 2,186. Their late fetches are 7.6 us per core, and 1.0 more in stretch 0. They cost next to nothing where another engine holds the stretch, their whole length where PE does (stretches 5 and 7, about 3.5 us). They differ from core to core, which may be why the cores lie 2 us further apart; no run isolates that.
- **The first loads** (-3.5) gave -2.3 to -3, the waits named, 4.9 us, went, and a new one came from the V16 load beside the stores. The edge loads, "at most +0.5", are nearly free only in the new place: issued in the old one they cost ACT 6.2 us (experiment 15).
- The rivals: none ends at 947 by its own mechanism. Rival 3 comes nearest in what it says, and its 939 fails for the same two missing terms.

The Trainium skill (SBUF — State Buffer, Who interferes with whom) says that a VectorE instruction with two SBUF inputs contends with a GpSimd one that reads SBUF. DVE's masks are of that kind, and the runs agree in direction. Timeline of DVE and POOL in the changed kernel, the same A1 mask twice:

```profile
640.60 0.67 DVE L1617 TENSOR_TENSOR PA<-PA,mskA 128x1024 bf16<-128x1024 bf16 x1
...
815.18 2.35 POOL L1690 TENSOR_SCALAR_AFFINE_SELECT PH<-PX 128x512 bf16<-128x512 bf16 x2
816.74 1.30 DVE L1617 TENSOR_TENSOR PA<-PA,mskA 128x1024 bf16<-128x1024 bf16 x1
```

With POOL idle (its next select begins at 641.22) the mask takes 0.67 us, beside the two selects 1.30, and these take 2.35 where the pair takes 1.9 elsewhere and 1.5 undisturbed. Rival 3 was worked out with 1 us for this, which is what DVE's busy time gained (26.0 to 27.1).

The Trainium skill (TensorEngine Tiling (Array Packing), Restrictions and Gotchas) says that column tiling switches fast weight loading off. Nothing of a slow load shows here in the time: 32 such products take 0.56 us.

What stays open: what in the value loads delays a fetch, since spreading them does not help; why the time ahead of the last round differs by 2 to 4 us; what makes the end 3 us longer without stops; and whether ACT, at 26.9 of 27.9 us, is all that holds the b=0 stretch once its evictions are ACT's, since no run lightens ACT there.

## What to carry to other kernels

Count instructions as well as time when products get smaller: an engine that takes its program through the same DMA engines as the data can stand still in the middle of a row, with no semaphore to show for it, and the cost appears only where that engine is the bound. For the engine that becomes the floor, a busy sum is not enough; read what stands ahead of each instruction that another engine waits for, and move the one that frees a tile ahead of the ones that nobody waits for. And a load's price at its issue depends on the loads issued just ahead of it: a 24 KB load at the end of a row cost ACT 3 us.

## What was not expected of the hardware

- PE stops inside a row of products, up to 3.5 us, ending 0.6 to 1.0 us after a 16 KB packet of the instruction queue; the attention stage has none with 2,186 recorded products and 8.6 us per core, stretch 0 included, with 3,852.
- Products of 64 x 64 x 64 columns over the four quarters of PE: 32 in 0.56 us, where eight of 128 columns take 0.41.
- DVE and POOL lengthen each other without either being full: cutting 4.6 us of selects on POOL took 1.4 us off DVE's busy time, and the stretch got 1.7 us shorter.
- A DMA issue on ACT took 0.38 us alone and 1.8 to 3.2 us right behind other large loads, without regard to its size (768 KB: 1.8 and 2.2; 96 KB: 3.0; 24 KB: 3.2).
